# Latent gate product: low parts of its four weight units by VectorE in place of GpSimd

**Profile.** One profiled execution on the slowest core, in us unless ns is written; L12 is line 12 of the kernel. 1 busy time (PEld: TensorE's weight loads), 2 busy tenths in 40 slices (PEclk: granted clock), 3 DMA queues, 4 the chain that ended last, 5 costly groups with the idle time before them and its releaser, 6 DMA issues. The chain is left out here.

```text
span 1618.7 us, 18784 instructions
## 1 busy us (share of the span) xinstructions
PE 1468.9 (91%) x6932; PEld 1148.6 (71%) x6932; DVE 650.0 (40%) x1411; ACT 709.7 (44%) x1190; POOL 538.9 (33%) x243
## 2 busy tenths in 40 slices
PE   3999888998899997999899999999999897989887
PEld 3777665666678765857778777888878776767665
DVE  2185553344430224247954341334232633333333
ACT  4452325225542636445455655354233444444451
POOL 3255211002344321413422243324443254544440
PEclk9999999689999998999999999999999798999898
DMA  4122211002443121312211222222432364454532
GB/s 136 59 85 68 63 40 47 15 21 79 168 148 104 52 66 40 104 39 65 98 53 59 64 94 70 72 66 85 163 101 92 114 200 157 157 170 142 176 92 101
DMA packets 98444, 150.74 MB, mean 93 GB/s; under 512 B 11918, under 2 KB 46916, under 8 KB 98340
## 3 DMA queue, kind: packets, MB, share of 16 engines
q1 hardware_dynamic: 95248, 144.59, 27.3%
q10 hardware_dynamic: 2804, 4.72, 1.0%
q0 software_dynamic: 288, 0.02, 0.0%
HBM read 143.01 MB, written 6.29 MB: 92 GB/s over the span
## 5 line engine op out<-in xcount | busy, mean ns | idle before, releaser
L812 POOL TENSOR_TENSOR w_lo<-raw,w_hi 128x1024 fp32r<-128x1024 f32 (+2 forms) x166 | 395.9, 2398 | 892.4 <-ACT w_hi L1507 872.5
L861 PE MATMUL ps<-w_hi,act_hi 128*128 128x512 f32 (+1 forms) x560 | 233.5, 417 | 7.5 <-POOL w_lo L812 5.9
L1507 ACT ACTIVATE w_hi<-raw 128x1024 fp32r<-128x1024 f32 (+1 forms) x174 | 175.5, 1034 | 125.3 <-PE ps L863 122.8
L862 PE MATMUL ps<-w_lo,act_hi 128*128 128x512 f32 (+1 forms) x560 | 220.8, 394 | 0.0
L863 PE MATMUL ps<-w_hi,act_lo 128*128 128x512 f32 (+1 forms) x560 | 220.5, 394 | 0.0
L861 PE MATMUL ps<-w_hi,mix_hi 128*128 128x512 f32 x432 | 181.7, 421 | 8.6 <-DVE mix_lo L2084 6.4
L862 PE MATMUL ps<-w_lo,mix_hi 128*128 128x512 f32 x432 | 171.5, 397 | 0.0
L863 PE MATMUL ps<-w_hi,mix_lo 128*128 128x512 f32 x432 | 171.2, 396 | 0.0
L861 PEld LDWEIGHTS ps<-w_hi,act_hi 128*128 128x128 f32 (+1 forms) x560 | 105.7, 189 | 47.8 <-issue 13.4
L863 PEld LDWEIGHTS ps<-w_hi,act_lo 128*128 128x128 f32 (+1 forms) x560 | 105.2, 188 | 25.6
L862 PEld LDWEIGHTS ps<-w_lo,act_hi 128*128 128x128 f32 (+1 forms) x560 | 105.7, 189 | 24.2 <-issue 1.7
(11 more groups left out here) (494 smaller groups left out, 2630.2 us busy)
## 6 DMA issues: line engine op xcount, KB each, us to landing
raw<-in_w_in SPq DMA_DIRECT2D x92, 512.0 KB, 3.4
raw<-in_w_out SPq DMA_DIRECT2D x16, 512.0 KB, 3.6
raw<-in_w_mem_kv SPq DMA_DIRECT2D x16, 512.0 KB, 4.2
raw<-in_w_gate SPq DMA_DIRECT2D x32, 256.0 KB, 3.1
raw<-in_w_up SPq DMA_DIRECT2D x32, 256.0 KB, 4.0
raw_more<-in_w_down SPq DMA_DIRECT2D x16, 512.0 KB, 3.9
raw_more<-in_w_gate SPq DMA_DIRECT2D x32, 256.0 KB, 3.2
raw_more<-in_w_up SPq DMA_DIRECT2D x32, 256.0 KB, 4.0
```

Of the source, the lines that this page charges most:

```text
L812: pool.tensor_tensor(lo[:, 0:a], raw_slot(g)[:, 0:a], hi[:, 0:a].bitcast(F32), ALU.subtract).then_inc(*POOL.done(("w_lo", g)))
L861: pe.matmul(dst, l_hi, r_hi, start=start, stop=False, skip_group_check=skip)
L862: pe.matmul(dst, l_hi, r_lo, start=False, stop=False, skip_group_check=skip)
L1507: nc.scalar.activation(split_slot(g)[0][:, 0:a], raw_slot(g)[:, 0:a], ACTF.Copy).then_inc(*ACT.done(("w_hi", g)))
```

**Timings so far.**

| | before |
|---|---|
| median of 3 runs | 1618.15 us (1606.62 to 1629.43) |
| profiled execution, its own time | 1620.54 us |
| its span | 1618.7 us |
| PE busy | 1468.9 us, 91% |
| DVE busy | 650.0 us, 40% |
| ACT busy | 709.7 us, 44% |
| POOL busy | 538.9 us, 33% |
| granted TensorE clock, 165 to 170 us | 1.00 |
| 170 to 175, 175 to 180, 180 to 185 us | 0.85, 0.50, 0.97 |

**Task.**

```python
h = rmsnorm(cat(meta_tokens, x)) * ln_w        # 528 x 1024
z_mla = silu(h @ w_in[:, 1440:1952])           # 1024 -> 512, this product
y_mla = attention(q, k, v) * z_mla             # q, k normalised per head and rotated (rope)
```

**Change tried.** The four units of `mla_z` get their low parts from VectorE. VectorE's program issues them at new places: units 0 and 1 at the step `conv`, ahead of the convolution; units 2 and 3 at the parts (unit 0, bank 0) and (unit 1, bank 0) of `mla_z`, which in VectorE's order come behind `mla_norm` 4. GpSimd skips them and passes to the unit that follows.

```diff
         def low_by(g):
 
+            if first_unit["mla_z"] <= g < first_unit["mla_z"] + n_units("mla_z"):
+                return DVE
             if first_unit["mem_kv0"] <= g < mem_end:
                 return DVE if (g - first_unit["mem_kv0"]) % 2 else POOL
...
-            mem_fill = [first_unit["mem_kv0"]]
+            mem_fill = [first_unit["mla_z"]]
             for step, *a in order:
+                if step == "conv":
+                    mem_low(first_unit["mla_z"] + 2)
...
                     if a[0].startswith("mem_kv") and a[2] == 0:
                         mem_low(min(mem_end, first_unit[a[0]] + a[1] + 3))
+                    if a[0] == "mla_z" and a[2] == 0:
+                        mem_low(first_unit[a[0]] + min(n_units(a[0]), a[1] + 3))
```

**After the run.** Change in run time: +1.0%.

| | before | after |
|---|---|---|
| median of 4 runs each, same chip | 1623.72 us (1606.62 to 1629.43) | 1636.95 us (1630.82 to 1642.24) |
| ratio, 95% interval | | 1.010 (1.0054 to 1.0147) |
| span of the profiled execution | 1618.7 us | 1640.2 us |
| PE busy | 1468.9 us, 91% | 1484.1 us, 90% |
| DVE busy | 650.0 us | 656.4 us |

The changed kernel is slower: its median is 13.2 us higher, the ratio is 1.010, and its interval runs from 9 to 24 us. Lines after the change lie two further down in kernel.py (L861 is now L863, the low part's line is L2597).

The account below looks back on a forecast made before the run. TensorE, busy 91% of the span, was taken to bound the kernel. Transposes 12 us later, plus 3 us for the clock, of which 1 to 2 come back, gave net about 13 us: 1631 us, range 1619 to 1641.

Parts of the forecast that it names:

- The main cause: Gate product: VectorE issues units 2 and 3's low parts behind the last `mla_norm`, so unit 2 starts about 15 us later.
- The sum, term by term: Gate product to transposes: 12 us later start, 3 us for the clock, 1 to 2 back; net about 13 us.
- cost of the clock: Units 2 and 3: idle time drops the clock to 0.50; some 7 us at half speed cost 3 us.
- the later start of unit 2: Gate product: low part there at about 172.5, where TensorE could start at 157.62 before; about 15 us later.
- the wait of 3.40 us for k: Ahead of the transposes: TensorE's idle time for the last rotated k, made by VectorE, disappears; 3.40 us.
- The norms, shrunk as forecast: VectorE's norms: with two of four GpSimd subtractions left, some 4 to 5 us less; they end near 171.
- the slip of the convolution: Convolution, with units 0 and 1's low parts issued behind its last input: it slips by about 3 us.
- The wait of unit 2: TensorE ahead of unit 2 of the gate product: idle for about 14 us, enough to drop the clock.
- the wait of 1.62 us for unit 0: TensorE behind the convolution's last input: it waits for unit 0's low part, forecast at some 1.5 us.
- What came back: Transposes, behind units 2 and 3: they run warm, returning 1 to 2 us of the clock's 3 us.
- The strongest way to the other side: Norms end near 163 us, unit 2 hardly waits, the 3.40 us vanish: about 1615 us; no separate chance given.
- What the prediction had only as scatter: Whole kernel: the scatter of the runs, said to make most of the width of 1619 to 1641 us.

**Why the prediction was right, and where its numbers were off.**

The kernel became slower because of where VectorE's program has the new work: it issues the low parts of units 2 and 3 behind its norms, and TensorE stood idle for 11.03 us until the first of them came. Forecast was a slower kernel by this path, 1631 us against 1618.15, in the range 1619 to 1641, with 0.95 for a difference within 2%; measured was 1636.95 us, a ratio of 1.010 (1.0054 to 1.0147) to a kernel before at 1623.72 us. The path was right. That 13 us were forecast and the medians differ by 13.2 us is in part luck, as the terms below show.

- **The main cause, as forecast.** VectorE runs its program in order. TensorE, which had waited 2.05 us for unit 2, waited 11.03 us. From the last input of the convolution to the first transpose it took 40.2 us instead of 28.1, 12.1 us more. With only these two low parts moved ahead of the norms, and all four still on VectorE, that stretch took 28.4 us and the kernel was no slower than before. With GpSimd making all of them and TensorE merely held until the norms were done, it took 41.1 us and the ratio to the kernel before was 1.010.
- **The sum, term by term.** The forecast had the transposes 12 us later before any cost of the clock, added 3 us for the clock and took 1 to 2 back: 13 us net. The stretch measured 12.1 us with the clock's cost in it, so 10.0 stand against the 12, 2.1 against the 3, and 2.0 came back: 10.1 us net. The terms of the 12 (15 us for the later start of unit 2, less the wait of 3.40 us for k) give only some 11.5. The later start was the term that was sized too high: unit 2 began 13.5 us later, counted from the convolution's last input. The 3 us by which the medians exceed this 10.1 lie behind the stretch or in the scatter of four runs each, and no term of the forecast stood for them.
- **The engine was not the cause.** VectorE needs 1.2 us for such a subtraction where GpSimd needs 2.4. With all four on VectorE at places where it had time (two while it waited for the product ahead of the convolution, two ahead of the norms), the same stretch took 26.4 us, less than before.
- **The norms, shrunk as forecast.** The prediction let the norms end near 171 us, 27 us after the convolution's last input at 144.3, since fewer GpSimd subtractions would lie beside them; they ended 25.6 us after it (142.97 to 168.54). The norms themselves fell from 17.95 to 13.45 us, the 4 to 5 us forecast. Sized too high was the slip of the convolution behind the low parts of units 0 and 1: 3 us forecast, with 1.3 to 1.8 us for a subtraction; 2.1 us measured, since a subtraction with no GpSimd work beside it took 1.2. In the trace the collision is plain: a rope operation of 0.29 us takes 2.3 to 2.5 us beside a GpSimd subtraction. The Trainium skill, page "SBUF — State Buffer", section "Who interferes with whom", says that a `tensor_tensor` with both inputs in SBUF contends with GpSimd's reads; the trace agrees, by those 0.29 and 2.4 us.
- **The wait of unit 2 and the clock, both sized too high.** 14 us of idle time ahead of unit 2 were forecast, 11.03 measured. The norms ended earlier than forecast, and TensorE reached unit 2 later: the wait of 1.62 us for unit 0 (some 1.5 forecast) also brought half clock behind it (0.50 from 145 to 150 us), which was not in the prediction. It ran out of work 15.7 us after the convolution's last input, where 12.7 were forecast (157 us in the old timeline) and 11.2 measured before the change. The clock did fall to 0.50 and cost 2 us where 3 were forecast: units 2 and 3 took 13.4 us instead of 11.3. Matmuls of 512 columns followed each other every 0.427 us there and every 0.23 us when warm. The Trainium skill, page "TensorE: Matmul & The Clock Gate", section "Wait — 56ns, not 53.3ns?", gives 426.7 ns for N = 512 at 1.2 GHz; the trace agrees.
- **What came back.** The transposes and first scores ran warm instead of at 0.50: by the first transpose of the retention's q and k, 2.0 of the 12.1 us had come back, where 1 to 2 were forecast, so that the delay stood at 10.1 us at that point.
- **The strongest way to the other side did not happen.** It had the norms end near 163 us without GpSimd work beside them, and unit 2 hardly wait. Two GpSimd subtractions were still beside them, each with a rope operation of 2.3 to 2.4 us, and the norms started 12.1 us after the convolution's last input instead of 10.1; they ended at 168.5 us.
- **What the prediction had only as scatter.** The profiled executions differ by 21.5 us, of which 12.4 come from a later part of the attention that ran at half clock for longer. With all four low parts on VectorE where it had time, so that nothing was late, that later part took 109.5 us, against 96.6 in the profiled execution before and 109.0 in that of the change; so this difference occurs without the change's delay. Whether the delay makes the longer form likelier stays open: all three kernels with unit 2 late had it in their one profiled execution, and one of four others.

**What to carry to other kernels.**

Work moved to another engine inherits that engine's place in program order: before asking whether the engine is faster, ask what it does just ahead of the new instruction and when the consumer wants the result. Here a subtraction of half the length, issued behind 13 us of norms, cost more than its saving; the same work issued ahead of them cost nothing. And when two profiled spans differ by more than the stretch of the change does, compare milestones: one level of the clock, far behind the change, can double the apparent effect.

**What the runs showed of the hardware.**

The granted clock fell after an idle time of only 1.62 us ahead of unit 0 (0.50 from 145 to 150 us), while 2.05 us of idle time ahead of unit 2 before the change left it at 1.00. Windows of the kernel before, with the clock third from the end:

```profile
145.00:150.00 5.00, 5.00 (x23) 4.06 (x22) 4.16 (x7) 0.63 (x1) 0.00 (x0) 1.00 0.00 0
155.00:160.00 5.00, 2.95 (x13) 2.11 (x12) 4.97 (x3) 2.54 (x3) 5.00 (x3) 1.00 0.27 68
```

What differs in the rows is the work just before the idle time: 16-column matmuls for the meta tokens in the first case, 512-column ones in the second. The same idle time behind the same narrow matmuls brought the clock down in all three kernels in which VectorE made the first pair of low parts at the step `conv` (0.50, 0.71 and 0.50 in that window), and in the four kernels without that idle time the clock was 1.00 there, with the same narrow matmuls. No run varied the work ahead of the idle time alone, so that it decides is not shown.

The stretch from the retention's first transpose to the low parts of the latent attention's output had two lengths, about 96 and 109 us, though the diff touches no instruction of it. Over 275 to 395 us TensorE was busy for 91 to 93% in either form (108.9, 110.4 and 111.1 of 120 us), and the granted clock was lower in the longer one (0.76 from 295 to 315 us against 0.50). Why the clock took the one course or the other is not shown.
